# A hybrid decoder layer on eight cores: two history tiles brought in as three pieces of 2, 2 and 4 channel blocks

## The chip, the cores and the metric

One Trainium2 chip, all eight cores. Every core runs the same program on its own 128 prompt tokens and one sample token. The metric is device time of the slowest core in microseconds (us); the profile is that of core 7, the slowest of its execution. Engines are named as in the profile: PE (TensorE), DVE (VectorE), ACT (ScalarE), POOL (GpSimd), SP (SyncE, which here only issues transfers).

## What is computed

One decoder layer in float32. The part that matters here is the input projection of the tokens before a core's own chunk: keys, values and gates of up to 896 history tokens, from which the recurrent state ahead of the chunk is built.

```python
hn = rmsnorm(x, g_mix)
proj = jnp.einsum('btd,dc->btc', hn, w_in)          # D_MODEL = 1024 channels
k = proj[..., W:2*W] * dh**-0.5                     # W = 512
v = proj[..., 2*W:3*W]
gates = proj[..., 4*W:4*W+2*H] + b_gate             # H = 4 heads
h_cell, C1, n1, m1 = mlstm_chunkwise(q, k, v, gates[..., :H], gates[..., H:], C0, n0, m0, chunk)
...
x = x + mix @ w_out                                 # mix: heads and pooled channels
h2 = rmsnorm(x, g_ffn)
x = x + (silu(h2 @ w_gate) * (h2 @ w_up)) @ w_down  # 2816 wide
y = rmsnorm(x, g_final)
```

## The kernel before

**The first stage.** The history lies in 7 tiles of 128 tokens (`x_hist`, tile j in buffer j % 3 of `xh_raw`), each of 8 channel blocks k of 128 x 128. The weights of keys, values and gates lie in 8 chunks `w_kv[k]` of 128 x 1032 words (516 KB), chunk k for channel block k. TensorE multiplies in a rounded format, so each operand is split in a rounded part and the rest: ACT writes `kv_hi` (line 580, function `hi`), DVE writes `kv_lo` (line 732, function `lo`); for a history tile ACT writes part 0 of `xh_mov` (line 587, `hist_hi`; line 591, `first_hi`) and POOL part 1 by a subtraction (line 506, `hist_lo`; line 511). DVE's `lo` reads the chunk and `kv_hi`; POOL's subtraction reads the raw tile and its rounded part.

**TensorE.** After 14 warm-up products of a constant, `kv_tokens((0, 1), range(KT))` (line 1166) works off tiles 0 and 1 together: for each k, for each of the two tiles, three terms (rounded x rounded, rest x rounded, rounded x rest) of three products each. So a group of nine products stands for one channel block of one tile: the profile shows it as a row of six with `kv_hi` and a row of three with `kv_lo`. Tiles 2 to 6 and the core's own chunk follow one by one, with all their weights already split. After that come the projections of the own tokens, the attention-like part, the output projection (line 1315), gate and up projection (line 1087) and down projection (line 1372), all with one pass of weights streamed from memory.

**What the products of k wait for.** Semaphores that count: `w_hi` and `w_lo` (weight chunk k rounded, rest made), `first_hi` and `first_lo` (channel blocks 0 and 1 of tiles 0 and 1, `K1 = 2`), and at k = 2 `xh_lo`, the other six blocks of the tile. Tile 2 also waits for `k_evac`: ACT's copy of tile 0's keys out of the accumulator (line 603), since tile 2 uses the same bank.

**What sets the order.** Each engine has its program written out by hand. SP issues transfers in the order of its program (lines 413 to 461): `load_first` (128 KB), `load_chunk`, `load_hist` (384 KB for tiles 0 and 1). ACT works strictly in the order of its program: a rounding that waits for its transfer holds all that stands behind it. The code of the order:

```python
load_first(0); vecs; load_first(1); load_chunk(1)      # SP
load_hist(0); load_chunk(2); load_hist(1)
for j in range(3, J_Q): load_chunk(j)
...
hi(1); hist_hi(0); hist_hi(1)                          # ACT
for j in range(2, J_Q): hi(j)
```

Chunk 0 comes in two halves that ACT itself issues. Behind the eight chunks come tile 2, the gate weights, the own tokens `x_own` and the constants; on ACT the square of the own tokens (line 621), on DVE its sum, then on ACT the square of tile 0 (line 599) and the key copies (line 603).

Of the kernel before, what the change touches and what calls it, by code (L numbers as in the profile page):

```python
# [19 lines left out]
F32 = mybir.dt.float32  # L20
F32R = mybir.dt.float32r
ACT = mybir.ActivationFunctionType
# [30 lines left out]
def spans(cols):  # L53
# [20 lines left out]
K1 = 2  # L74
# [12 lines left out]
    "pool_set": "ones_set*2 half_set rows_zeroed first_lo*2 ubuf_first own_xn_lo",  # L87
    "pool_second": "v_tok_one s_decayed win1 win2 win3 win4 h_rstd s_rstd",
    "act_norm": "tables first_hi*2 own_sq wg_hi*2 own_std own_xn_hi hist_std",
# [20 lines left out]
def trunk_program():  # L110
# [165 lines left out]
    with ExitStack() as ctx:  # L276
# [19 lines left out]
        first_in = [sem(f"first_in{i}") for i in range(2)]  # L296
# [110 lines left out]
        def _(sp):  # L407
            def load_hist(j):
                if j >= 3:
                    sp.wait_ge(xh_lo, j - 2)  # L410
                    sp.wait_ge(xh_sq, j - 2)
                ks = slice(K1 if j < 2 else 0, KT)
                sp.dma_start(xh_raw[:, j % 3, ks], x_hist_d[j, :, ks]).then_inc(xh_in[j % 3], 16)

            def load_first(j):

                sp.dma_start(xh_raw[:, j, 0:K1], x_hist_d[j, :, 0:K1]).then_inc(first_in[j], 16)

# [30 lines left out]
            load_first(0)  # L449
            sp.dma_start(vecs[:], vecs_d).then_inc(vecs_in, 16)  # L450
            load_first(1)
            load_chunk(1)
            load_hist(0)
            load_chunk(2)
            load_hist(1)
            for j in range(3, J_Q):
                load_chunk(j)
# [38 lines left out]
        def _(pool):  # L496
# [5 lines left out]
            def hist_lo(j):  # L502

                pool.wait_ge(xh_hi, j + 1)
                ks = slice(K1 if j < 2 else 0, KT)
                pool.tensor_tensor(xh_mov[j % 3][:, 1, ks], xh_raw[:, j % 3, ks], xh_mov[j % 3][:, 0, ks].bitcast(F32),  # L506
                                   ALU.subtract).then_inc(xh_lo, 1)

            for j in range(2):
                pool.wait_ge(*at("first_hi", j + 1))  # L510
                pool.tensor_tensor(xh_mov[j][:, 1, 0:K1], xh_raw[:, j, 0:K1], xh_mov[j][:, 0, 0:K1].bitcast(F32), ALU.subtract)\
                    .then_inc(ev["first_lo"], 1)
# [60 lines left out]
        def _(act):  # L573
# [8 lines left out]
            def hist_hi(j):  # L582
                act.wait_ge(xh_in[j % 3], 16 * (j // 3 + 1))
                if j >= 3:
                    act.wait_ge(kv_done, j - 2)
                ks = slice(K1 if j < 2 else 0, KT)
                act.activation(xh_mov[j % 3][:, 0, ks], xh_raw[:, j % 3, ks], ACT.Copy).then_inc(xh_hi, 1)  # L587

            def first_hi(j):
                act.wait_ge(first_in[j], 16)  # L590
                act.activation(xh_mov[j][:, 0, 0:K1], xh_raw[:, j, 0:K1], ACT.Copy).then_inc(ev["first_hi"], 1)
# [17 lines left out]
            first_hi(0)  # L609
# [3 lines left out]
            first_hi(1)  # L613
            hi(1)
            hist_hi(0)
            hist_hi(1)
            for j in range(2, J_Q):
                hi(j)
# [463 lines left out]
        def _(pe):  # L1082
# [53 lines left out]
            def kv_tokens(tiles, ks, begin=True, end=True):  # L1136

                terms = ((0, kv_hi), (1, kv_hi), (0, kv_lo))
                for i, k in enumerate(ks):
# [5 lines left out]
                    for j, x, w in order:  # L1145
                        head = x == 0 and w is kv_hi
                        if head:
                            if j < 2 and k == 0:
                                pe.wait_ge(*at("first_hi", j + 1))
                            elif j == HT:  # L1150
                                pe.wait_ge(*at("own_xn_lo"))
                            elif j < 2 and k == K1 or j >= 2 and first:
                                pe.wait_ge(xh_lo, j + 1)
                            if j == 0 and k:
                                pe.wait_ge(w_hi, k + 2)
                            if first and j >= 2:
                                pe.wait_ge(k_evac, min(j, HT) - 1)
                                pe.wait_ge(v_evac, min(j, HT) - 1)
# [318 lines left out]
```

## Time and profile before

| | us |
|---|---|
| median of 3 runs | 289.22 (288.87 to 289.36) |
| the profiled execution's own time | 289.06 |
| its span on core 7, first to last instruction | 287.5 |
| spans of the eight cores | 284.1 to 287.5 |
| TensorE busy on core 7 | 274.9 (96% of the span), 2127 products |
| ACT, POOL, DVE busy on core 7 | 64.2, 38.3, 103.5 |

The span is what the trace shows; the time of the execution is 1.56 us longer (289.06 - 287.5). Busy time of TensorE is the sum over its products, whose ends are modelled; the start of a row of products, and the bracket behind it with the idle time before it and what ended it, are what to read.

### The profile page before, as it was taken

How to read it: one execution, taken by the hardware profiler on the slowest of the kernel's cores; microseconds unless marked ns; L12 is line 12 of the kernel's file. 1: busy time of each engine (PE TensorE's matmuls, PEld its weight loads, DVE VectorE, ACT ScalarE, POOL GpSimd, SP SyncE). 2: the span in 40 equal slices, each digit the busy share in tenths (PEclk: the TensorE clock that was granted, in tenths of full speed). 3: DMA queues.
4: the chain of work that ended last, by engine and by line, in shares of the span. 5: the costliest groups of instructions: out<-in, count | busy, mean ns of one | idle time of the engine just before them, and what ended most of it. 6: DMA issues, size and time to landing. Idle time of an engine off the chain costs nothing.

```text
span 287.5 us, 5617 instructions; the slowest of 8 cores (284.1 to 287.5 us)
## 1 busy us (share of the span) xinstructions
PE 274.9 (96%) x2127; PEld 262.4 (91%) x2127; DVE 103.5 (36%) x227; ACT 64.2 (22%) x127; POOL 38.3 (13%) x42
## 2 busy tenths in 40 slices
PE   7759999999999999999999999999999999999991
PEld 8549999999999879999999999999999999999990
DVE  0346357663618439142852133222222222000003
ACT  2476123332402501000314241000000002110101
POOL 2241132533000006102312100000000000010100
PEclk9998999999999999999999999999999999999997
DMA  6995202248042003999999999999999999920001
GB/s 143 309 327 195 73 2 74 74 136 304 2 146 73 0 2 88 215 324 348 337 340 351 178 87 306 300 339 345 332 347 326 272 336 347 327 104 0 2 0 74
DMA packets 18098, 56.70 MB, mean 197 GB/s; under 512 B 3348, under 2 KB 3608, under 8 KB 18072
## 3 DMA queue, kind: packets, MB, share of 16 engines
q1 hardware_dynamic: 17632, 55.29, 62.7%
q10 hardware_dynamic: 440, 1.06, 1.7%
q8 instruction: 17, 0.28, 0.4%
q14 instruction: 9, 0.07, 0.1%
HBM read 55.22 MB, written 1.12 MB: 196 GB/s over the span
## 4 chain that ended last, share of the span: by engine, by line
PE 91%; DMA 4%; DVE 1%; SPq 1%; ACT 1%; issue 1%; DVEq 0%; ACTq 0%
PE ps L1087 35%; PE ps L1166 30%; PE ps L1372 14%; PE ps L1315 5%; DMA xh_raw<-x_hist 4%; PE ps L1246 2%; DVE kv_lo L732 1%; ACT kv_hi L580 0%; PE ps L1096 0%; PE ps L1173 0%; SPq L441 0%; DVE rstd L1074 0%; PE ps L1304 0%; PE ps L1273 0%; PE ps L1265 0%
## 5 line engine op out<-in xcount | busy, mean ns | idle before, releaser
L1166 PE MATMUL ps<-kv_hi,xh_mov 128*128 128x512 f32 x336 | 64.1, 326 | 3.7 <-ACT kv_hi L580 3.3
L1166 PEld LDWEIGHTS ps<-kv_hi,xh_mov 128*128 128x128 f32 x336 | 52.8, 192 | 9.6 <-issue 4.7
L1087 PE MATMUL ps<-xn,more 128*128 128x129 f32 x446 | 50.6, 274 | 0.0
L1087 PEld LDWEIGHTS ps<-xn,more 128*128 128x128 f32 x446 | 50.2, 191 | 0.0
L1166 PE MATMUL ps<-kv_lo,xh_mov 128*128 128x512 f32 x168 | 36.0, 324 | 1.1 <-DVE kv_lo L732 1.1
L1166 PEld LDWEIGHTS ps<-kv_lo,xh_mov 128*128 128x128 f32 x168 | 28.1, 191 | 3.9 <-issue 1.4
L1087 PE MATMUL ps<-xn,ring 128*128 128x129 f32 x256 | 28.9, 274 | 0.0
L1087 PEld LDWEIGHTS ps<-xn,ring 128*128 128x128 f32 x256 | 28.7, 191 | 0.0
L1372 PE MATMUL ps<-hid,more 128*128 128x129 f32 x236 | 26.7, 274 | 0.0
L1372 PEld LDWEIGHTS ps<-hid,more 128*128 128x128 f32 x236 | 26.5, 191 | 0.0
L1063 DVE TENSOR_TENSOR gu<-ps,rstd 128x258 f32<-128x258 f32 x22 | 9.4, 426 | 43.4 <-PE ps L1087 43.3
L506 POOL TENSOR_TENSOR xh_mov<-xh_raw,xh_mov 128x1024 fp32r<-128x1024 f32 (+1 forms) x7 | 17.0, 2428 | 33.7 <-ACT xh_mov L587 33.7
L712 ACT ACTIVATE sig<-gu 128x129 f32<-128x129 f32 x22 | 6.9, 312 | 64.4 <-DVE gu L1063 64.4
L732 DVE SCALAR_TENSOR_TENSOR kv_lo<-ring,vecs_sb,kv_hi 128x1032 fp32r<-128x1032 f32 (+2 forms) x9 | 10.8, 1237 | 16.6 <-ACT kv_hi L580 16.5
L1087 PE MATMUL ps<-hn,ring 128*128 128x129 f32 (+1 forms) x128 | 16.1, 283 | 0.0
L1087 PEld LDWEIGHTS ps<-hn,ring 128*128 128x128 f32 x128 | 15.4, 191 | 0.0
L1072 DVE TENSOR_TENSOR x_own_sb<-ps,x_own_sb 128x129 f32<-128x129 f32 x8 | 2.3, 292 | 36.0 <-PE ps L1372 36.0
L760 DVE TENSOR_REDUCE hist_ssq<-sq 128x128 f32<-128x1024 f32 x7 | 14.0, 2002 | 2.1 <-PE ps L1173 1.9
L1315 PE MATMUL ps<-mix,more 128*128 128x129 f32 x128 | 14.6, 275 | 0.0
L1315 PEld LDWEIGHTS ps<-mix,more 128*128 128x128 f32 x128 | 14.4, 191 | 0.0
L1372 PE MATMUL ps<-hid,ring 128*128 128x129 f32 x116 | 13.1, 274 | 0.0
L1372 PEld LDWEIGHTS ps<-hid,ring 128*128 128x128 f32 x116 | 13.0, 191 | 0.0
(225 smaller groups left out, 251.1 us busy)
## 6 DMA issues: line engine op xcount, KB each, us to landing
more<-w_gu SPq DMA_DIRECT2D x28, 512.0 KB, 18.7
ring<-w_gu SPq DMA_DIRECT2D x16, 512.0 KB, 19.3
more<-w_down SPq DMA_DIRECT2D x11, 512.0 KB, 17.6
ring<-w_quo SPq DMA_DIRECT2D x8, 512.0 KB, 5.1
more<-w_out SPq DMA_DIRECT2D x8, 512.0 KB, 15.6
ring<-w_kv SPq DMA_DIRECT2D x7, 516.0 KB, 13.1
xh_raw<-x_hist SPq DMA_DIRECT2D x5, 512.0 KB, 3.7
ring<-w_down SPq DMA_DIRECT2D x5, 512.0 KB, 19.4
```

Of the source, the lines that this page charges most:

```text
L506: pool.tensor_tensor(xh_mov[j % 3][:, 1, ks], xh_raw[:, j % 3, ks], xh_mov[j % 3][:, 0, ks].bitcast(F32), ALU.subtract).then_inc(xh_lo, 1)
L712: act.activation(sig[:, f % 2, :], gu[:, f % 2, 0, :], ACT.Sigmoid).then_inc(sig_done, 1)
L732: dve.scalar_tensor_tensor(out=kv_lo[:, j, cols_], in0=raw_chunk(j)[:, cols_], scalar=vec("g_mix", j), in1=kv_hi[:, j, cols_].bitcast(F32) ...
L760: dve.tensor_reduce(hist_ssq[:, j % 2, :], sq_h.rearrange("p k t -> p t k"), AX.X, ALU.add).then_inc(xh_ssq, 1)
L1063: dve.tensor_tensor(gu[:, s], ps[:, b:b + 2, 0:N], across(rstd2[:], 2), ALU.mult).then_inc(gu_norm, 1)
L1072: dve.tensor_tensor(own(n), ps[:, DOWN_BANK[n], 0:N], own(n), ALU.add).then_inc(x_final, 1)
L1087: ins = pe.matmul(out, w[:, i, :], mov(k), start=begin and i == 0, stop=end and i == len(ks) - 1)
L1166: ins = pe.matmul(out, tokens(j, x, k), c(w[:, k]), start=first and head, stop=last and w is kv_lo)
L1246: ins = pe.matmul(nv[:, h // 2, h % 2, :], k_hist[:, j, h * P:(h + 1) * P], v_hist[:, j, h, :], start=j == 0, stop=j == HT - 1)
L1315: ins = pe.matmul(ps[:, OUT_BANK[n], 0:N], w[:, k, :], mix[:, k, :], start=begin and k == ks[0], stop=end and k == ks[-1])
L1372: ins = pe.matmul(out, w[:, f - a, :], hid[:, f, :], start=f == 0, stop=f == FT - 1)
```

## The change

The first two tiles, each fetched before as blocks 0 to 1 and 2 to 7, are fetched, rounded and subtracted as blocks 0 to 1, 2 to 3 and 4 to 7. The second pieces are issued right behind weight chunk 1, the last pieces behind chunk 3 (the fourth of eight), and ACT's and POOL's programs follow that order. TensorE's products stand as before; at k = 2 they now wait for the second piece and at k = 4 for the last.

```diff
-K1 = 2
+FIRST_K = ((0, 2), (2, 4))
+REST_K = 4
...
-            def load_first(j):
-
-                sp.dma_start(xh_raw[:, j, 0:K1], x_hist_d[j, :, 0:K1]).then_inc(first_in[j], 16)
+            def load_first(j, piece):
+
+                ks = slice(*FIRST_K[piece])
+                sp.dma_start(xh_raw[:, j, ks], x_hist_d[j, :, ks]).then_inc(first_in[j][piece], 16)
...
-            load_first(0)
+            load_first(0, 0)
             sp.dma_start(vecs[:], vecs_d).then_inc(vecs_in, 16)
-            load_first(1)
+            load_first(1, 0)
             load_chunk(1)
+            load_first(0, 1)
+            load_first(1, 1)
+            load_chunk(2)
+            load_chunk(3)
             load_hist(0)
-            load_chunk(2)
             load_hist(1)
-            for j in range(3, J_Q):
+            for j in range(4, J_Q):
                 load_chunk(j)
...
-            for j in range(2):
-                pool.wait_ge(*at("first_hi", j + 1))
-                pool.tensor_tensor(xh_mov[j][:, 1, 0:K1], xh_raw[:, j, 0:K1], xh_mov[j][:, 0, 0:K1].bitcast(F32), ALU.subtract)\
-                    .then_inc(ev["first_lo"], 1)
+            for piece, (a, b) in enumerate(FIRST_K):
+                for j in range(2):
+                    pool.wait_ge(*at("first_hi", 2 * piece + j + 1))
+                    pool.tensor_tensor(xh_mov[j][:, 1, a:b], xh_raw[:, j, a:b], xh_mov[j][:, 0, a:b].bitcast(F32), ALU.subtract)\
+                        .then_inc(ev["first_lo"], 1)
...
-            first_hi(1)
+            first_hi(1, 0)
             hi(1)
+            first_hi(0, 1)
+            first_hi(1, 1)
+            hi(2)
+            hi(3)
             hist_hi(0)
             hist_hi(1)
-            for j in range(2, J_Q):
+            for j in range(4, J_Q):
                 hi(j)
...
-                            elif j < 2 and k == K1 or j >= 2 and first:
+                            elif j < 2 and k == FIRST_K[1][0]:
+                                pe.wait_ge(*at("first_lo", 2 + j + 1))
+                            elif j < 2 and k == REST_K or j >= 2 and first:
                                 pe.wait_ge(xh_lo, j + 1)
```

SP's transfers before, from the second tile's first piece on (`xh_raw<-x_hist` is a piece of a tile, `ring<-w_kv` a weight chunk, the size behind it words per partition):

```order
L417 DMA xh_raw<-x_hist 128x256
L441 DMA ring<-w_kv 128x1032
L413 DMA xh_raw<-x_hist 128x768
L441 DMA ring<-w_kv 128x1032
L413 DMA xh_raw<-x_hist 128x768
L441 DMA ring<-w_kv 128x1032 x5
L413 DMA xh_raw<-x_hist 128x1024
```

And the same stretch now:

```order
L419 DMA xh_raw<-x_hist 128x256
L443 DMA ring<-w_kv 128x1032
L419 DMA xh_raw<-x_hist 128x256 x2
L443 DMA ring<-w_kv 128x1032 x2
L414 DMA xh_raw<-x_hist 128x512 x2
L443 DMA ring<-w_kv 128x1032 x4
L414 DMA xh_raw<-x_hist 128x1024
```

Ahead of chunk 2 stood one piece of 768 words per partition and now stand two of 256; ahead of chunk 3 stood two of 768 and now stand the same two of 256. The rest of 512 words each has moved behind chunk 3; ahead of chunk 4 the sum is as before.

ACT's roundings before, from chunk 1 on, with what each waits for (`ring_in2` is the landing of chunk 2, `xh_in0` and `xh_in1` those of the last pieces of tiles 0 and 1):

```order
L580 ACTIVATE kv_hi<-ring,vecs_sb 128x1032 [waits ring_in1]
L587 ACTIVATE xh_mov_91<-xh_raw 128x768 [waits xh_in0]
L587 ACTIVATE xh_mov_92<-xh_raw 128x768 [waits xh_in1]
L580 ACTIVATE kv_hi<-ring,vecs_sb 128x1032 [waits ring_in2]
L580 ACTIVATE kv_hi<-ring,vecs_sb 128x1032 [waits ring_in3]
L580 ACTIVATE kv_hi<-ring,vecs_sb 128x1032 [waits ring_in4]
```

And now (`first_in0_1` and `first_in1_1` are the landings of the second pieces):

```order
L586 ACTIVATE kv_hi<-ring,vecs_sb 128x1032 [waits ring_in1]
L598 ACTIVATE xh_mov_91<-xh_raw 128x256 [waits first_in0_1]
L598 ACTIVATE xh_mov_92<-xh_raw 128x256 [waits first_in1_1]
L586 ACTIVATE kv_hi<-ring,vecs_sb 128x1032 [waits ring_in2]
L586 ACTIVATE kv_hi<-ring,vecs_sb 128x1032 [waits ring_in3]
L593 ACTIVATE xh_mov_91<-xh_raw 128x512 [waits xh_in0]
L593 ACTIVATE xh_mov_92<-xh_raw 128x512 [waits xh_in1]
L586 ACTIVATE kv_hi<-ring,vecs_sb 128x1032 [waits ring_in4]
```

Between chunk 1 and chunk 2 stand two small roundings in place of two large ones, and the large remainder stands between chunk 3 and chunk 4. POOL has two subtractions more, in the same order as ACT's roundings.

## Rows read from the trace of the kernel before

**Rows 1.** The page: shares of the chain that ended last, by engine.
```profile
PE 91%; DMA 4%; DVE 1%; SPq 1%; ACT 1%; issue 1%; DVEq 0%; ACTq 0%
```

**Rows 2.** Span and mean granted TensorE clock of three cores.
```profile
core 3: 284.1 us, clock 0.991
core 4: 284.6 us, clock 0.990
...
core 7: 287.5 us, clock 0.988
```

**Rows 3.** Timeline of core 7, PE: start, duration, products, [idle before <- what ended it].
```profile
15.42 0.63 PE L1166 MATMUL ps<-kv_lo,xh_mov 128*128 128x512 f32 x3
18.34 1.17 PE L1166 MATMUL ps<-kv_hi,xh_mov 128*128 128x512 f32 x6 [2.29 <-ACT kv_hi L580]
20.36 0.73 PE L1166 MATMUL ps<-kv_lo,xh_mov 128*128 128x512 f32 x3 [0.84 <-DVE kv_lo L732]
...
28.10 1.10 PE L1166 MATMUL ps<-kv_hi,xh_mov 128*128 128x512 f32 x6
...
38.03 1.13 PE L1166 MATMUL ps<-kv_hi,xh_mov 128*128 128x512 f32 x6
```

**Rows 4.** Timeline of core 7, ACT.
```profile
16.31 0.84 ACT L587 ACTIVATE xh_mov<-xh_raw 128x768 fp32r<-128x768 f32 x1 [3.20 <-DMA xh_raw<-x_hist]
17.06 4.38 ACT L580 ACTIVATE kv_hi<-ring,vecs_sb 128x1032 fp32r<-128x1032 f32 x4
22.69 1.16 ACT L580 ACTIVATE kv_hi<-ring,vecs_sb 128x1032 fp32r<-128x1032 f32 x1 [1.25 <-DMA ring<-w_kv]
24.91 1.16 ACT L580 ACTIVATE kv_hi<-ring,vecs_sb 128x1032 fp32r<-128x1032 f32 x1 [1.06 <-DMA ring<-w_kv]
...
31.21 1.06 ACT L599 ACTIVATE sq<-xh_raw 128x1024 f32<-128x1024 f32 x1 [2.12 <-DVE own_rstd L793]
```

**Rows 5.** The chain that ended last, core 7: start, duration, what.
```profile
3.39 0.58 SPq L441
4.02 12.21 DMA xh_raw<-x_hist
...
18.30 1.92 DVE kv_lo L732
```

**Rows 6.** Timeline of core 7, POOL.
```profile
17.30 1.82 POOL L506 TENSOR_TENSOR xh_mov<-xh_raw,xh_mov 128x768 fp32r<-128x768 f32 x1 [1.83 <-ACT xh_mov L587]
```

**Rows 7.** Stretches of core 7: engines' busy times, granted clock, DMA share, GB/s.
```profile
12.00:16.00 4.00, 3.30 (x19) 2.69 (x18) 1.29 (x1) 1.11 (x2) 2.21 (x1) 1.00 1.01 344
...
22.00:24.00 2.00, 2.00 (x8) 1.71 (x8) 1.87 (x3) 1.16 (x1) 0.00 (x0) 0.50 0.96 310
```

**Rows 8.** The same view of core 3, one stretch.
```profile
22.00:24.00 2.00, 2.00 (x15) 1.79 (x14) 1.82 (x2) 1.30 (x2) 0.00 (x0) 1.00 0.92 307
```

**Rows 9.** Timeline of core 3, PE, its wait at channel block 2.
```profile
16.02 1.17 PE L1166 MATMUL ps<-kv_hi,xh_mov 128*128 128x512 f32 x6 [0.51 <-ACT kv_hi L580]
```

**Rows 10.** Timeline of core 4, PE: first products, channel block 2, tile 2.
```profile
8.65 3.90 PE L1166 MATMUL ps<-kv_hi,xh_mov 128*128 128x512 f32 x12 [1.71 <-ACT kv_hi L580]
...
15.86 0.64 PE L1166 MATMUL ps<-kv_lo,xh_mov 128*128 128x512 f32 x3
...
18.68 0.71 PE L1166 MATMUL ps<-kv_lo,xh_mov 128*128 128x512 f32 x3 [0.86 <-DVE kv_lo L732]
...
34.77 1.13 PE L1166 MATMUL ps<-kv_hi,xh_mov 128*128 128x512 f32 x6
```

**Rows 11.** Timeline of core 3, ACT: the first and last of seven key copies.
```profile
32.97 0.60 ACT L603 ACTIVATE k_hist<-ps 128x512 f32<-128x512 f32 x1 [1.86 <-PE ps L1166]
...
93.73 0.60 ACT L603 ACTIVATE k_hist<-ps 128x512 f32<-128x512 f32 x1 [0.29 <-PE ps L1166]
```

**Rows 12.** The same two of core 7.
```profile
36.87 0.60 ACT L603 ACTIVATE k_hist<-ps 128x512 f32<-128x512 f32 x1 [4.60 <-PE ps L1166]
...
97.63 0.60 ACT L603 ACTIVATE k_hist<-ps 128x512 f32<-128x512 f32 x1 [0.29 <-PE ps L1166]
```

More of the change, by code:

```diff
@@ L86 @@
 STEPS = {
-    "pool_set": "ones_set*2 half_set rows_zeroed first_lo*2 ubuf_first own_xn_lo",
+    "pool_set": "ones_set*2 half_set rows_zeroed first_lo*4 ubuf_first own_xn_lo",
     "pool_second": "v_tok_one s_decayed win1 win2 win3 win4 h_rstd s_rstd",
-    "act_norm": "tables first_hi*2 own_sq wg_hi*2 own_std own_xn_hi hist_std",
+    "act_norm": "tables first_hi*4 own_sq wg_hi*2 own_std own_xn_hi hist_std",
     "act_gates": "gates_rows row_abs row_exp row_ln f_abs f_exp f_ln hist_w g_row em_row s_exp",
@@ L295, in trunk_program @@
         xh_in = [sem(f"xh_in{i}") for i in range(3)]
-        first_in = [sem(f"first_in{i}") for i in range(2)]
+        first_in = [[sem(f"first_in{j}_{i}") for i in range(len(FIRST_K))] for j in range(2)]
         ring_in = [sem(f"ring_in{i}") for i in range(NSLOT)]
@@ L411, in load_hist @@
                     sp.wait_ge(xh_sq, j - 2)
-                ks = slice(K1 if j < 2 else 0, KT)
+                ks = slice(REST_K if j < 2 else 0, KT)
                 sp.dma_start(xh_raw[:, j % 3, ks], x_hist_d[j, :, ks]).then_inc(xh_in[j % 3], 16)
-            def load_first(j):
-                sp.dma_start(xh_raw[:, j, 0:K1], x_hist_d[j, :, 0:K1]).then_inc(first_in[j], 16)
+            def load_first(j, piece):
+                ks = slice(*FIRST_K[piece])
+                sp.dma_start(xh_raw[:, j, ks], x_hist_d[j, :, ks]).then_inc(first_in[j][piece], 16)
             def source(j):
@@ L504, in hist_lo @@
                 pool.wait_ge(xh_hi, j + 1)
-                ks = slice(K1 if j < 2 else 0, KT)
+                ks = slice(REST_K if j < 2 else 0, KT)
                 pool.tensor_tensor(xh_mov[j % 3][:, 1, ks], xh_raw[:, j % 3, ks], xh_mov[j % 3][:, 0, ks].bitcast(F32),
                                    ALU.subtract).then_inc(xh_lo, 1)
-            for j in range(2):
-                pool.wait_ge(*at("first_hi", j + 1))
-                pool.tensor_tensor(xh_mov[j][:, 1, 0:K1], xh_raw[:, j, 0:K1], xh_mov[j][:, 0, 0:K1].bitcast(F32), ALU.subtract)\
-                    .then_inc(ev["first_lo"], 1)
+            for piece, (a, b) in enumerate(FIRST_K):
[3 more added lines that the diff above has]
+                        .then_inc(ev["first_lo"], 1)
             for j in range(4):
@@ L585, in hist_hi, with first_hi @@
                     act.wait_ge(kv_done, j - 2)
-                ks = slice(K1 if j < 2 else 0, KT)
+                ks = slice(REST_K if j < 2 else 0, KT)
                 act.activation(xh_mov[j % 3][:, 0, ks], xh_raw[:, j % 3, ks], ACT.Copy).then_inc(xh_hi, 1)
-            def first_hi(j):
-                act.wait_ge(first_in[j], 16)
-                act.activation(xh_mov[j][:, 0, 0:K1], xh_raw[:, j, 0:K1], ACT.Copy).then_inc(ev["first_hi"], 1)
+            def first_hi(j, piece):
+                act.wait_ge(first_in[j][piece], 16)
+                ks = slice(*FIRST_K[piece])
+                act.activation(xh_mov[j][:, 0, ks], xh_raw[:, j, ks], ACT.Copy).then_inc(ev["first_hi"], 1)
             def hist_square(j):
@@ L608, in _ @@
             act.activation(warm[:], eps[:], ACT.Sqrt).then_inc(ev["tables"], 1)
-            first_hi(0)
+            first_hi(0, 0)
             act.wait_ge(vecs_in, 16)
```

## Prediction, made before the changed kernel was run

> **What bounds the kernel now.** The page's chain comes first: 91% of it is TensorE [rows 1], so the time is products plus whatever keeps TensorE from them. Its waits come next; the long ones lie in tiles 0 and 1, and the timeline of PE on core 7 shows them [rows 3]. Channel block 1 ends with three products at 15.42. The six of block 2 start only at 18.34, after 2.29 us of idle time that ACT's `kv_hi` ends, and its three products with `kv_lo` wait another 0.84 us for DVE. Then there is a second loss: around 22 to 24 us the granted clock is 0.50, the lower level of 1.2 GHz, though nothing is waited for [rows 7]. On core 3 the wait at block 2 was 0.51 us [rows 9] and the clock in the same stretch is 1.00, that is 2.4 GHz [rows 8]. So what fell with the longer idle time is the clock, and its cost goes with that idle time.
>
> Why was `kv_hi` of chunk 2 late? ACT's timeline tells it [rows 4]: ACT stood still for 3.20 us until tile 1's large piece landed at 16.31, rounded it, and only then turned to chunk 2 at 17.06. Chunks 2 to 5 then went through in one row of four without a wait, so chunk 2 had long been there. The transfer that all waited for was issued at 4.02 and took 12.21 us [rows 5].
>
> Does a gain there reach the end? Cores 3 and 7 answer it. Their first key copy starts at 32.97 and 36.87, their last at 93.73 and 97.63 [rows 11, 12]: the 3.90 us that core 3 was ahead are still 3.90 us sixty microseconds later. Their spans differ by 3.4 us [rows 2], so of 3.9 us some 0.5, an eighth, is given back in the rest.
>
> **The change part by part.**
>
> *The queue ahead of chunk 2.* Before, chunk 2 and both 384 KB pieces had to land; now chunk 2 and two of 128 KB: 512 KB (0.524 MB) less. At the 344 GB/s of this stretch [rows 7] that is 1.5 us; at the 310 GB/s of the other, 1.7 us. The large piece landed by 16.31; so chunk 2, now last of what block 2 needs, by 14.6 to 14.8. The bounds: if two small pieces cost the queue as much as two large ones, 16.3; if DVE's and ACT's work were all that counted, block 2 would not wait at all, which is the same in effect as 14.7. I take 14.7. Two issues more on SP cost 0.58 us each [rows 5] and are hidden behind transfers that land ten microseconds after they are issued.
>
> *ACT.* Between chunk 1 and chunk 2 it now rounds two small pieces, each less than the 0.84 us of a large one [rows 4]; they land ahead of chunk 2, while ACT would otherwise wait. Then 1.16 us for chunk 2 [rows 4]: ready at 14.7 + 1.2 = 15.9. TensorE comes free for block 2 at 15.42 + 0.47 = 15.89 (a group of nine takes 9.93 / 7 = 1.42 us from 28.10 to 38.03 on core 7 [rows 3], a third of it for the three). So the 2.29 us go, to within a few tenths.
>
> *DVE and POOL.* The `kv_lo` that TensorE waited 0.84 us for took 1.92 us [rows 5]: it began at 18.30, while POOL's subtraction ran from 17.30 to 19.12 [rows 6]. Now POOL's two small subtractions are over before chunk 2 is rounded, and the large remainders come behind chunk 3. So `kv_lo` of chunk 2 begins at 15.9 without POOL beside it and is needed after the six products, two thirds of 1.42, at 16.84. Its duration alone is 1.1 (1.92 less the 0.82 of overlap) to 1.9, a wait of 0.2 to 1.0; I take 0.3, near the lower end, since nothing overlaps, against 0.84. The Trainium skill, page "SBUF — State Buffer", section "SBUF: two separate sides", says that VectorE and GpSimd share one port pair as an exclusive lock, held for a whole instruction. The 1.92 us beside the overlap agree; by that rule one remainder of POOL could hold back a later `kv_lo` for its whole length, which is bounded by the 1.82 us of the larger piece [rows 6].
>
> *The remainders, needed at block 4.* TensorE reaches block 4 four groups after 15.89, at 21.6. The remainders and chunk 3 are together as many bytes as before ahead of chunk 4, which was rounded third of the four that began at 17.06 [rows 4], from about 19.2. Roundings of the remainders (under 0.84 us each) fall before that. POOL's two, at most 1.82 us each, begin at about 18 and end by 21.7; the first tile's is needed at 21.6 and was ready at 20, the second tile's at 23.0. `kv_lo` of chunk 4, if POOL holds it until 21.7, ends by 23.0, against 22.5: 0.5 us at the worst, nothing if the remainders take two thirds of the larger piece, as their size says.
>
> *The clock.* If block 2 does not wait, nothing like the idle time of 2.29 us is left, and the stretch at the lower level should go. On core 7 it cost what is left of the total below: 5.1 - 2.3 - 0.8 = 2.0 us, the refill of the pipeline after two stops included.
>
> *The sum on each deciding core.* From block 2 on there are 12 groups of nine to tile 2. At 1.414 us (core 4 had 11 in a row at that pace, ending at 34.77 [rows 10]) that is 17.0 us. Core 7: 15.89 + 17.0 = 32.9, 5.1 us before 38.03 [rows 3]; with the 0.3 for `kv_lo` 33.2, 4.8 earlier, or 4.2 at the end after the eighth given back: a span of 287.5 - 4.2 = 283.3. Core 4: its first products came late, at 8.65, and took 3.90 us for twelve [rows 10], so its block 1 ends later than core 7's; at block 2 it waited little, then 0.86 us for `kv_lo`. 15.86 + 0.47 + 17.0 = 33.3 against 34.77: 1.4 us, 1.3 at the end, a span of 284.6 - 1.3 = 283.3. Core 3, at 284.1, ends at 282.8 if it gains as much as core 4; the other five lay between core 4 and core 7, and I assume of them that they waited and gain as core 7 does. So a core that started late is now as slow as any. Slowest span 283.3; with the 1.56 us outside the span (289.06 - 287.5) 284.9. The profiled execution lies 0.16 us under the median of the runs. I predict **284.9 us**, 1.5% under 289.22; 0.2% is about what a measurement of this kernel can tell from no change.
>
> *What is late next.* Tile 2 may not start before ACT has copied tile 0's keys, and ACT stands behind the square of tile 0, which begins at 31.21 and takes 1.06 [rows 4]: a chain from the landing of the own tokens that the change does not move. On core 7 the copy can end at 32.27 + 0.60 + 0.1 = 33.0. Tile 2 is now reached at 33.2, so this is hardly a wait, but it is the floor: a finish of tiles 0 and 1 more than 0.2 us earlier would bring nothing.
>
> **The rivals.**
>
> *A late start decides.* A core that has both a late first block, as core 4 here, and a stretch at the lower clock in its first blocks loses up to the 2.0 us above and block 2's gain does not touch it. For it: the stretch depends on when the first transfers land, and eight cores draw. Against: core 4 was such a core and still ended 2.9 us before core 7. Price: 1 to 2 us on the forecast, 286 to 287.
>
> *Each transfer costs the queue a fixed time besides its bytes.* Chunks 6 and 7 were taken up at 22.69 and 24.91 [rows 4], 2.22 us apart for 516 KB, where 344 GB/s would make 1.54. If the other 0.7 us were a fixed cost, two transfers more make chunk 4 1.4 us later: rounded by 19.2 + 1.4 + 1.2 = 21.8, against 21.6, a wait of 0.2: 285.1, hardly another result. If all 2.22 were fixed, chunk 4 would be rounded at 24.8, 3.2 us late: 288.1. That is the far end, since bytes do cost time. The Trainium skill, page "DMA: Bandwidth & Descriptors", section "Anatomy of one DMA — SWDGE (gpsimd) path", speaks against this change more strongly: about 2 us fixed per transfer, measured on another issuing path. An estimate by that figure: chunk 4 comes 4 us later, block 4 waits 2.8 us, and the sum is 287.7. The 2.22 us of a whole chunk speak against it.
>
> *Nothing comes of it.* If the small pieces land as late as the large one did, at about 16.3, chunk 2 is rounded at about 17.9 instead of 18.2, TensorE waits as before, and the clock falls as before: 288.5 to 289.2. For it: the large pieces took 12.21 us from issue, ten times what their bytes need. Against: that was the queue ahead of them.
>
> *Slower.* ACT's two small roundings stand ahead of chunk 2 and hold it strictly. It decides from the point at which the second one lands after 16.3: with a rounding as long as a large one, chunk 2 then starts later than at 17.06. A second piece delayed once more by 512 KB at 344 GB/s and rounded like a large one would cost 1.5 us behind that point: 290.7. For it speaks only that no row here shows a piece of 256 words in the middle of a full queue.
>
> *The weights behind give it back.* The later stages stream weights; a TensorE that is 4 us earlier could run out of them. Given back whole, that is the old 289.1. Against: core 3 was 3.9 us earlier and lost 0.5 of it, and that is in the sum; a second eighth would make 285.4.
>
> **How the numbers follow.** Forecast 0.68, a late start 0.15, a fixed cost that is nearly the whole 0.05, weights behind 0.03, nothing 0.05, slower 0.04. The range: below, without a late start core 7's floor is left, about 284.7, and if the first transfers of every core land well, some 1.4 less (the spans lie 3.4 us apart [rows 2]), 283.3; above, the late start's 287. 283.3 to 287.0 leaves out about 0.15. Faster by over 0.2%: 0.92; within: 0.04; slower: 0.04.
>
> **What will show it.** On core 7 and its like, the six products of block 2 follow block 1 with no bracket of over 0.5 us; ACT rounds chunk 2 two microseconds earlier, at about 14.7; the granted clock is 1.00 from 16 to 26 us; tile 2 starts at 33 rather than 38. Among the slowest cores is one whose first products come late. Wrong would be: ACT standing before `xh_mov` until 16 again; a new bracket at block 4 by POOL or DVE; a bracket at tile 2 ended by ACT's key copy of over 0.5 us; or spans that fall by much less than the start of tile 2.

## The result, and the profile after

| | before | after |
|---|---|---|
| median of 5 runs each, us | 289.17 (288.17 to 289.36) | 284.35 (284.10 to 285.12) |
| ratio, 95% interval | | 0.9853 (0.9833 to 0.9873) |
| the profiled execution's own time | 289.06 | 285.12 |
| its slowest span | 287.5 (core 7) | 283.6 (core 0) |
| mean of the eight first key copies | 34.58 | 31.22 |

1.5% faster; forecast were 284.9 us and a range of 283.3 to 287.0. The profiled execution is the slowest of the five. Executions in which cores of one die ran at a much lower clock throughout (over 300 us) are left out of all medians, ranges and ratios, here and below.

The page's chain, against [rows 1]: TensorE has one point more, DMA one less.

```profile
PE 92%; DMA 3%; DVE 1%; ACT 1%; SPq 0%; issue 0%; DVEq 0%; ACTq 0%
```

Spans and mean granted clock, against [rows 2]:

```profile
core 0: 283.6 us, clock 0.991
...
core 4: 281.8 us, clock 0.992
...
core 7: 282.3 us, clock 0.993
```

The cores lie 1.8 us apart, where they lay 3.4 apart before. Core 7, before the slowest, is 5.2 us shorter. Its PE, against [rows 3] (start, duration, rows of products, idle before and what ended it):

```profile
9.57 1.64 PE L1179 MATMUL ps<-kv_hi,xh_mov 128*128 128x512 f32 x9 [0.99 <-ACT xh_mov L598]
...
13.36 0.71 PE L1179 MATMUL ps<-kv_lo,xh_mov 128*128 128x512 f32 x3 [0.21 <-DVE kv_lo L743]
...
14.86 0.63 PE L1179 MATMUL ps<-kv_lo,xh_mov 128*128 128x512 f32 x3
15.33 1.09 PE L1179 MATMUL ps<-kv_hi,xh_mov 128*128 128x512 f32 x6
16.27 0.63 PE L1179 MATMUL ps<-kv_lo,xh_mov 128*128 128x512 f32 x3
...
32.28 1.13 PE L1179 MATMUL ps<-kv_hi,xh_mov 128*128 128x512 f32 x6
```

The lines have moved: 1179 was 1166; on ACT 586 was 580, 593 was 587, 598 was 591, 606 was 599 and 610 was 603. Block 1 ends with the three at 14.86 and block 2 follows at 15.33 with no bracket; its three with `kv_lo` (16.27) have none either. The last wait of tiles 0 and 1 is the 0.21 us at 13.36, in block 1. From block 2 to tile 2 it is 32.28 - 15.33 = 16.95 us for 12 groups. On the other cores the longest bracket at block 2 is 0.21 us (core 6, for `kv_lo`). ACT of core 7, against [rows 4]:

```profile
11.72 0.71 ACT L598 ACTIVATE xh_mov<-xh_raw 128x256 fp32r<-128x256 f32 x2
12.91 1.16 ACT L586 ACTIVATE kv_hi<-ring,vecs_sb 128x1032 fp32r<-128x1032 f32 x1 [0.48 <-DMA ring<-w_kv]
14.53 1.16 ACT L586 ACTIVATE kv_hi<-ring,vecs_sb 128x1032 fp32r<-128x1032 f32 x1 [0.46 <-DMA ring<-w_kv]
16.20 1.32 ACT L593 ACTIVATE xh_mov<-xh_raw 128x512 fp32r<-128x512 f32 x2 [0.51 <-DMA xh_raw<-x_hist]
18.19 2.42 ACT L586 ACTIVATE kv_hi<-ring,vecs_sb 128x1032 fp32r<-128x1032 f32 x2 [0.67 <-DMA ring<-w_kv]
...
29.93 1.06 ACT L606 ACTIVATE sq<-xh_raw 128x1024 f32<-128x1024 f32 x1 [2.15 <-DVE own_rstd L804]
31.12 0.60 ACT L610 ACTIVATE k_hist<-ps 128x512 f32<-128x512 f32 x1
...
91.88 0.60 ACT L610 ACTIVATE k_hist<-ps 128x512 f32<-128x512 f32 x1 [0.29 <-PE ps L1179]
```

From chunk 2 on each rounding is now taken up as its transfer lands, with waits of about half a microsecond, where one wait of 3.20 us stood before. The first key copy (31.12) has no idle time ahead of it, where ACT had waited 4.60 us for TensorE [rows 12]: ACT is just in time now. POOL of core 7, against [rows 6]:

```profile
12.27 2.23 POOL L517 TENSOR_TENSOR xh_mov<-xh_raw,xh_mov 128x256 fp32r<-128x256 f32 x2 [1.97 <-ACT xh_mov L598]
16.98 2.55 POOL L511 TENSOR_TENSOR xh_mov<-xh_raw,xh_mov 128x512 fp32r<-128x512 f32 x2 [2.47 <-ACT xh_mov L593]
```

Both remainders are done at 19.53; block 4 begins four groups after 15.33, at 20.95. And stretches of core 7, against [rows 7] (start and end, length, busy time of PE, PEld, DVE, ACT, POOL, granted clock, DMA share, GB/s):

```profile
12.00:16.00 4.00, 3.79 (x24) 3.29 (x23) 2.85 (x3) 2.75 (x4) 2.23 (x2) 1.00 1.03 331
...
22.00:24.00 2.00, 2.00 (x15) 1.79 (x14) 1.30 (x2) 1.56 (x2) 0.00 (x0) 1.00 0.96 300
```

The lower level (1.2 GHz) is gone: 15 products in 22 to 24 us, where there were 8. Before, six of eight cores had a stretch at 0.50 that began between 17 and 21 us; here no core has one before the end.

What remains in front is the start, as PE of core 0, the slowest, shows:

```profile
6.44 1.07 PE L1179 MATMUL ps<-kv_hi,xh_mov 128*128 128x512 f32 x3
8.90 1.64 PE L1179 MATMUL ps<-kv_hi,xh_mov 128*128 128x512 f32 x9 [1.38 <-ACT xh_mov L598]
...
12.24 1.18 PE L1179 MATMUL ps<-kv_hi,xh_mov 128*128 128x512 f32 x6 [0.77 <-ACT kv_hi L586]
```

It waits for tile 1's first piece and for chunk 1, transfers that the change left where they were. That alone does not make it the slowest: of the 1.3 us between its span and core 7's only 0.27 are there when the last stores are issued (278.79 against 278.52); the rest comes behind that, as the last experiments show.

### The profile page after: what moved, and what is told of

The parts are those of the page before. It is cut to its first block, busy times and chain, and to the rows that moved or that the text cites. A ratio compares the mean times of both kernels' runs of the same rounds, so it can differ in the third digit from the quotient of the medians.

```text
span 283.6 us, 5629 instructions; the slowest of 8 cores (281.8 to 283.6 us)
## 1 busy us (share of the span) xinstructions
PE 271.7 (96%) x2127; PEld 259.9 (92%) x2127; DVE 103.2 (36%) x227; ACT 64.6 (23%) x129; POOL 39.5 (14%) x44
## 4 chain that ended last, share of the span: by engine, by line
PE 92%; DMA 3%; DVE 1%; ACT 1%; SPq 0%; issue 0%; DVEq 0%; ACTq 0%
PE ps L1098 36%; PE ps L1179 31%; PE ps L1385 14%; PE ps L1328 5%; DMA ring<-w_kv 3%; PE ps L1259 2%; DVE kv_lo L743 0%; ACT kv_hi L586 0%; PE ps L1107 0%; PE ps L1186 0%; DVE rstd L1085 0%; PE ps L1317 0%; PE ps L1286 0%; PE ps L1278 0%; PE ps L1266 0%
## 5 line engine op out<-in xcount | busy, mean ns | idle before, releaser
L1179 PE MATMUL ps<-kv_hi,xh_mov 128*128 128x512 f32 x336 | 62.8, 322 | 2.3 <-ACT xh_mov L598 1.4
L1179 PEld LDWEIGHTS ps<-kv_hi,xh_mov 128*128 128x128 f32 x336 | 51.7, 188 | 7.7 <-issue 2.9
L511 POOL TENSOR_TENSOR xh_mov<-xh_raw,xh_mov 128x1024 fp32r<-128x1024 f32 (+1 forms) x7 | 16.1, 2301 | 25.7 <-ACT xh_mov L593 25.7
L1328 PEld LDWEIGHTS ps<-mix,more 128*128 128x128 f32 x128 | 14.4, 191 | 0.0
L1385 PE MATMUL ps<-hid,ring 128*128 128x129 f32 x116 | 13.1, 274 | 0.0
```

Source lines behind the costliest of these rows:

```text
L1179: ins = pe.matmul(out, tokens(j, x, k), c(w[:, k]), start=first and head, stop=last and w is kv_lo)
L1328: ins = pe.matmul(ps[:, OUT_BANK[n], 0:N], w[:, k, :], mix[:, k, :], start=begin and k == ks[0], stop=end and k == ks[-1])
L1385: ins = pe.matmul(out, w[:, f - a, :], hid[:, f, :], start=f == 0, stop=f == FT - 1)
```

## The experiments

The theory: block 2 waited because ACT had to round two large pieces ahead of chunk 2, the clock fell with that wait, and both are gone because what stands ahead of chunk 2 is now small, on ACT and in the queue. Rivals: only the place in ACT's order counts, not the size or order of the transfers; or only the transfers count; or the clock falls for another reason than the wait. Then: what sets the slowest core now?

**Only ACT's order** (kernel before, chunk 2 rounded between the two large pieces).

```diff
             hist_hi(0)
+            hi(2)
             hist_hi(1)
-            for j in range(2, J_Q):
+            for j in range(3, J_Q):
```

> The kernel before, with one line of ACT's program moved: chunk 2 is rounded ahead of tile 1's large piece instead of behind it. Transfers and pieces are as before. If what counts is the landing of the large pieces (my reading), block 2 of tile 0 starts at about 15.9 on a core like 7, but block 2 of tile 1 then waits for the large piece, its rounding and POOL's subtraction, until about 19, a wait of some 1.7 us instead of 2.3 and 0.8; the time falls part of the way, to 286 to 287.5 us. If ACT's order alone were the cause (rival), this gives the whole gain: 284.1 to 285.1 us. If neither matters, 289.2.

Measured: 286.3 us (285.83 to 286.6), ratio 0.9913 (0.9896 to 0.9930), as the theory expected. PE of core 7:

```profile
15.04 1.17 PE L1167 MATMUL ps<-kv_hi,xh_mov 128*128 128x512 f32 x6 [0.27 <-ACT kv_hi L580]
...
18.11 1.19 PE L1167 MATMUL ps<-kv_hi,xh_mov 128*128 128x512 f32 x6 [0.97 <-POOL xh_mov L506]
```

On core 7 the 2.29 us and the stretch at the lower level that followed them are gone with one rounding moved; seven cores wait 0.96 or 0.97 us and core 0 waits 0.86 for POOL's remainder of tile 1 instead. So ACT's order alone is worth some 2.5 of the 4.2 us, and the pieces and their places the rest.

Why the order alone does so much shows in the kernel before: chunk 2 had landed before tile 1's large piece. On core 7 it was issued at 3.39 [rows 5] (KB, then us from issue to landing):

```profile
ring<-w_kv SPq DMA_DIRECT2D x1, 516.0 KB, 11.9
```

That is 15.3 us, 1.8 ahead of its rounding at 17.06 [rows 4]. In the mean of the eight cores chunk 2 landed at 13.1 us and the large piece at 14.4.

**The remainders ahead of chunk 2** (changed kernel; three pieces, but all of both tiles ahead of chunk 2 in the queue).

```diff
-            load_chunk(2)
-            load_chunk(3)
             load_hist(0)
             load_hist(1)
-            for j in range(4, J_Q):
+            for j in range(2, J_Q):
```

> The changed kernel with its three pieces and ACT's and POOL's new order, but the last pieces issued ahead of chunk 2, so that the same bytes as in the kernel before stand ahead of chunk 2. If the bytes ahead of chunk 2 are what counts, chunk 2 lands about when the large piece did (14 to 16.3 by core), TensorE waits 1 to 1.6 us for its rounding at block 2, the kv_lo of chunk 2 is not held by POOL, and the clock may or may not fall: 285.7 to 287.5 us. If the small pieces and ACT's order alone are the cause (rival), nothing is lost: 284.1 to 285.1 us.

(What the expectation calls the same bytes as before stood ahead of chunk 2's rounding there; in the queue, 384 KB of them stood behind chunk 2.)

Measured: 286.47 (286.19 to 287.57), 0.9928 (0.9899 to 0.9956): about half of the gain lost, within the expected range. PE of core 7, then of core 0, then a stretch of core 0:

```profile
16.44 1.17 PE L1177 MATMUL ps<-kv_hi,xh_mov 128*128 128x512 f32 x6 [1.62 <-ACT kv_hi L584]
```

```profile
16.32 1.48 PE L1177 MATMUL ps<-kv_hi,xh_mov 128*128 128x512 f32 x6 [1.96 <-ACT kv_hi L584]
```

```profile
17.00:19.00 2.00, 2.00 (x8) 1.62 (x7) 1.26 (x2) 1.95 (x3) 0.13 (x1) 0.50 1.03 306
```

The wait is back, and on core 0, where it was longest, the lower clock follows it (284.6 us, the slowest). On core 3 it does not, after a wait almost as long:

```profile
15.57 1.18 PE L1177 MATMUL ps<-kv_hi,xh_mov 128*128 128x512 f32 x6 [1.85 <-ACT kv_hi L584]
```

```profile
18.00:20.00 2.00, 2.00 (x15) 1.84 (x14) 1.20 (x2) 2.00 (x3) 1.86 (x2) 1.00 0.96 266
```

So the length of a wait alone does not tell whether the clock falls; what else decides is open. The run also gives the price of bytes in the queue: ACT, which waits for the landing in both kernels, takes up chunk 2 at 14.71 us (mean of the eight cores; 14.27 to 15.22) against 12.82 in the changed kernel (11.93 to 13.28). 512 KB more ahead of it cost 1.89 us.

**Two pieces of four** (changed kernel, blocks 0 to 3 as one first piece).

```diff
-FIRST_K = ((0, 2), (2, 4))
+FIRST_K = ((0, 4),)
```

(The second pieces' transfers, roundings and the wait at block 2 go with it.)

> The changed kernel with two pieces of 4 and 4 blocks in place of three of 2, 2 and 4: the first four blocks of both tiles are fetched and rounded at the start, the rest behind chunk 3 as now. 256 KB more stand ahead of chunk 1 and 128 KB more ahead of the first products of either tile. If the queue works by bytes, blocks 0 and 1 come 0.5 to 1 us later and block 2 does not wait: 284.8 to 286 us. If each transfer had a price of its own that matters (rival), two transfers fewer make it no slower than the changed kernel: 284.1 to 284.6 us.

Measured: 285.79 (285.45 to 286.0), 0.9893 (0.9874 to 0.9912). PE of core 4, the slowest, and a stretch of it:

```profile
8.31 1.10 PE L1173 MATMUL ps<-kv_hi,xh_mov 128*128 128x512 f32 x3 [2.08 <-ACT kv_hi L584]
11.15 2.82 PE L1173 MATMUL ps<-kv_hi,xh_mov 128*128 128x512 f32 x9 [1.73 <-ACT xh_mov L596]
```

```profile
12.00:14.00 2.00, 2.00 (x9) 1.81 (x8) 1.13 (x1) 0.77 (x1) 0.42 (x1) 0.50 1.00 283
```

Nothing is lost at block 2. Larger first pieces move the wait to block 0, and there too the lower level follows the idle time (cores 3, 4 and 7). The third piece earns its microsecond (0.9893 against 0.9853) at the start.

**Filling the wait** (kernel before, with eight products of a constant ahead of block 2's).

```diff
+                            if j == 0 and k == 2:
+                                for _ in range(FILL):
+                                    pe.matmul(ps[:, 7, 0:P], ones[:], ones[:], start=True, stop=True)
```

> The kernel before with 8 products of a constant into an unused bank, put on TensorE just ahead of the products of block 2, where it waits; nothing else is changed, and the added products are work that the result does not use. They take some 1.8 us of the 2.29 us of waiting on core 7 and delay cores that hardly wait there by up to that. If the stretch at the lower clock comes from the idle time (my reading), the granted clock stays 1.00 from 20 to 24 us on core 7 and tile 2 starts there 1.5 to 2 us earlier, at about 36.3; the slowest span is then 286 or so and the time about 287.6 us. If the clock fell for another reason (rival), nothing changes: 289.2 us and a stretch at 0.50.

Measured: 287.98 (287.24 to 288.3), 0.9964 (0.9949 to 0.9978): faster, with work added. PE of core 7 and of core 1:

```profile
14.56 1.95 PE L1151 MATMUL ps<-ones 128*128 128x128 f32 x16
16.71 1.17 PE L1170 MATMUL ps<-kv_hi,xh_mov 128*128 128x512 f32 x6 [0.20 <-ACT kv_hi L581]
18.73 0.71 PE L1170 MATMUL ps<-kv_lo,xh_mov 128*128 128x512 f32 x3 [0.85 <-DVE kv_lo L733]
```

```profile
17.46 1.18 PE L1170 MATMUL ps<-kv_hi,xh_mov 128*128 128x512 f32 x6 [1.00 <-ACT kv_hi L581]
...
20.20 1.93 PE L1170 MATMUL ps<-kv_hi,xh_mov 128*128 128x512 f32 x6
```

Core 7 waits for the same `kv_hi` as before, but busy, and its clock stays at 1.00 from 16 to 26 us. Only core 1, which waited another microsecond, falls to 0.50 (six products in 1.93 us) and is the slowest. On the other seven cores no stretch at 0.50 follows, where six of eight had one before. So the clock falls with TensorE's idle time, and keeping it up is worth a microsecond (0.0036 of 289), though most of the wait itself stays. This holds without any change of transfers.

**The changed kernel once more**, run beside the kernels that follow, as their measure.

> The changed kernel unchanged, as the measure for the other three of this call: 284.1 to 285.1 us.

Measured: 285.11 (284.95 to 285.42), 0.9863 (0.9843 to 0.9884). PE of core 7, a stretch of it, and PE of core 6:

```profile
8.31 1.10 PE L1179 MATMUL ps<-kv_hi,xh_mov 128*128 128x512 f32 x3 [2.12 <-ACT kv_hi L586]
```

```profile
12.00:13.00 1.00, 1.00 (x6) 0.90 (x5) 0.00 (x0) 0.99 (x1) 0.00 (x0) 0.50 1.01 311
```

```profile
32.88 1.18 PE L1179 MATMUL ps<-kv_hi,xh_mov 128*128 128x512 f32 x6 [1.03 <-DVE v_hist L780]
```

Another draw: the slowest core (7, 283.5) has a late first chunk and the lower clock behind it, and cores 2, 4 and 5 wait 0.60 to 0.71 us at tile 2 for the key copy, core 6 for the copy of the values. Two things seem left, then: the late start and these copies. The remaining runs try to remove them.

**The key copy ahead of the square of tile 0** (changed kernel).

```diff
-            hist_square(0)
             hist_keys(0)
+            hist_square(0)
```

> The changed kernel with ACT's copy of tile 0's keys put ahead of the square of tile 0. In the changed kernel four of eight cores reach tile 2 up to 0.3 us before that copy is done (the floor named in the prediction). If the floor holds back the slowest core (rival), the time falls by 0.2 to 0.5 us, to about 284. My reading is that the slowest core, 0, waits for nothing there (ACT stood still 0.76 us ahead of its copy), so the wait goes on cores 2, 4, 5 and 6 and the time stays within 0.1 us of the changed kernel; the fetch of tile 3, which waits for the square, starts some 1.3 us later and is hidden.

Measured: 284.53 (284.16 to 286.28), 0.9852 (0.9827 to 0.9877). The waits at tile 2 are gone, but the interval overlaps that of the changed kernel beside it: a gain isn't shown. The slowest core of its profile (5, 284.7; the execution took 286.28) had a late start and a clock at 0.50 from 9.7 us for 6.8 us.

**Tile 1's first piece issued by ACT** (changed kernel, between the two halves of chunk 0, so that it comes earlier).

```diff
-            load_first(1, 0)
...
+            act.dma_start(xh_raw[:, 1, 0:FIRST_K[0][1]], x_hist_d[1, :, 0:FIRST_K[0][1]]).then_inc(first_in[1][0], 16)
```

> The changed kernel with the first piece of tile 1 issued by ACT between the halves of chunk 0 instead of by SP behind the vectors. If the place in SP's queue makes it late (it lands at 8.3 on core 0, where TensorE waits 1.38 us for it), it lands 1 us or more earlier and block 0 of tile 1 starts earlier; but block 1 begins only when chunk 1 is rounded (12.1 on core 0), so the time falls only on cores where block 0 ends later than that: 0 to 0.3 us, 284.1 to 284.6. If the first piece alone decided the start (rival), it falls by 0.8 us or more.

Measured: 288.56 (287.9 to 289.21), 0.9980 (0.9967 to 0.9993): missed by 4 us. ACT of core 0, its issues first, and its PE:

```profile
1.50 0.46 ACTq L612 DMA_DIRECT2D xh_raw<-x_hist  x1
1.98 0.45 ACTq L613 DMA_DIRECT2D ring<-w_kv  x1
...
11.61 0.73 ACT L585 ACTIVATE kv_hi<-ring,vecs_sb 128x520 fp32r<-128x520 f32 x1 [5.84 <-DMA ring<-w_kv]
```

```profile
12.48 3.35 PE L1179 MATMUL ps<-kv_hi,xh_mov 128*128 128x260 f32 x11 [5.41 <-ACT kv_hi L585]
```

The second half of chunk 0 and its rounding in the changed kernel, ACT of core 0:

```profile
1.50 0.46 ACTq L613 DMA_DIRECT2D ring<-w_kv  x1
...
5.55 1.34 ACT L586 ACTIVATE kv_hi<-ring,vecs_sb 128x512 fp32r<-128x512 f32 x2 [0.77 <-DMA vecs_sb<-vecs]
```

The second half of chunk 0 was issued 0.48 us later and rounded at 11.61, where both halves had been rounded by 6.9 (5.55 + 1.34). SP, with one issue less ahead of it, had meanwhile issued chunk 1 at 1.96. Issue to landing of the two, on core 0:

```profile
ring<-w_kv SPq DMA_DIRECT2D x1, 516.0 KB, 9.3
ring<-w_kv ACTq DMA_DIRECT2D x1, 260.0 KB, 9.5
```

So the half landed at 11.5, 0.2 us behind the whole of chunk 1, and on the other cores 0.2 to 1.4 us behind it. The piece itself did come earlier, as intended (6.7 us against 8.2 in the mean of the eight cores). TensorE then idles for 5.41 us, and the lower clock follows on all eight cores. One issue more on ACT undid nearly the whole change.

**Chunk 1 rounded in two parts**, the first with a count of its own, so that its keys can be multiplied earlier (changed kernel).

```diff
-                parts = (slice(0, W), slice(W, KV)) if j == 0 else (slice(0, KV),)
+                parts = (slice(0, W), slice(W, KV)) if j < 2 else (slice(0, KV),)
...
+                            if j == 0 and k == 1 and head and part == 1:
+                                pe.wait_ge(w_hi, 4)
```

> The changed kernel with ACT's rounding of chunk 1 done in two parts, as chunk 0's is, so that the key products of block 1 can start when the first 512 columns are rounded. On the cores whose block 1 waits for that rounding (0.77 us on core 0, 0.82 on core 3) it starts some 0.5 us earlier, and with the slowest core among them the time falls by 0.2 to 0.5 us, to 283.8 to 284.2. If these cores only run into the next wait, the key copy at tile 2 (rival), it falls by less than 0.1.

Measured: 284.85 (284.71 to 285.25), 0.9855 (0.9836 to 0.9873); not the gain that was expected. PE of core 2:

```profile
13.17 0.72 PE L1181 MATMUL ps<-kv_lo,xh_mov 128*128 128x512 f32 x3 [0.45 <-DVE kv_lo L743]
...
33.33 1.18 PE L1181 MATMUL ps<-kv_hi,xh_mov 128*128 128x512 f32 x6 [1.07 <-DVE v_hist L780]
```

What is won at block 1 is waited for again: for `kv_lo` there, and at tile 2.

**Both of these together** (rounding in two parts, key copy first).

> The changed kernel with both edits that each gave little: chunk 1 rounded in two parts, keys of tile 0 copied ahead of its square. The rounding in two parts ran into the copy of the keys at tile 2 (0.45 and 0.68 us on two cores), which the other edit takes out of the way. Theory (the two only help together): 283.9 to 284.5, and no bracket over 0.5 us at tile 2 by the key copy; the values of tile 0, which VectorE copies out, may still hold it. Rival (each gains nothing): 284.5 to 285.1, with DVE's v_hist as the new bracket at tile 2.

Measured: 284.95 (284.71 to 285.75), 0.9860 (0.9830 to 0.9890): no gain, the time of the rival. Its sign did not come: no core of the profile waits at tile 2, neither for the key copy nor for `v_hist`. So the waits there could be removed and the time did not move.

**More warm-up products**: 18 in place of 14 in the changed kernel; 18 and 22 with the key copy first.

```diff
-        WARM_UP = 14
+        WARM_UP = 18
```

> The changed kernel with 18 warm-up products instead of 14. The warm-up of 14 ended at 6.2 to 7.5 us in the two executions of the changed kernel; four more take 0.7 to 1.4 us (a product lasts 0.18 us at the upper pace and 0.35 at the lower one), so it ends at about 7 to 8.5. Theory (what is left on the slowest cores is a late start that lets the clock fall): less idle time ahead of the first products, the stretch at 0.50 from 9 to 14 us goes from most cores, and the slowest core, which had it in one of two executions, gains up to 1: 284.0 to 284.8, with no core held by more than its own start. Rival (idle time between the first pieces of the tiles counts, not ahead of them, so the warm-up can't help): stretches at 0.50 from 9 to 11 us remain in one to three cores, 284.4 to 285.1. Second rival (the warm-up itself delays the first products): first products on cores that began at 6.4 begin later by 0.7 us or more, and 285.2 or more.

> The same 18 warm-up products, and the keys of tile 0 copied ahead of the square of tile 0. With that copy out of the way an earlier end of tiles 0 and 1 reaches tile 2. Theory (late start and the copy are the two things left): no bracket at tile 2 by the key copy, no stretch at 0.50 before 16 us, 283.7 to 284.4. Rival (what is gained in front is lost behind, at the landing of the last store or in the draw of the first transfers): 284.4 to 285.1, not to be told from the key copy moved alone (284.53) nor from the changed kernel.

> 22 warm-up products, keys of tile 0 ahead of its square. The warm-up now ends at about 7.7 to 9.5 us, later than the first chunk is there on most cores. Theory: the first products are then held by the warm-up and not by a transfer, by up to 1.5 us on the cores that could begin at 6.4; since chunk 1 arrives no earlier, part of it is caught up while they would have waited for tile 1's first piece or chunk 1. Slowest core 284.2 to 285.2, no stretch at 0.50 before 16 us. If it is as fast as with 18 or faster, the first products were not worth having early at all, because TensorE had to wait for what follows in any case.

Measured: 285.07 (284.93 to 285.41), 0.9860 (0.9828 to 0.9891); 285.0 (284.3 to 285.88), 0.9859 (0.9827 to 0.9891); and 285.04 (284.36 to 285.4), 0.9861 (0.9826 to 0.9897). (A constant product takes 0.24 us at the upper level by the filler's row, 1.95 us for eight, and not the 0.18 of the expectation.) The early stretches at 0.50 did go: of all core spans of kernels with the changed order and 14 warm-up products, 20 of 192 had a mean clock of 0.989 or less, with 18 or 22 products 2 of 136. (In the profiles only cores with such a stretch show so low a mean.) The median did not move. So a clock that falls at the start is not what holds the median at 284.4 to 285.1, and my theory of what is left falls with that. With 22 products all starts were alike; spans of two cores, the shortest and one of the longest:

```profile
core 5: 282.1 us, clock 0.993
core 6: 282.7 us, clock 0.991
```

Here the first key copies lie between 30.55 and 31.18 us, with the last as much as 1.67 us earlier than in the second execution of the changed kernel (32.85). The last issue of stores is earlier by the same 1.67 (280.26 to 278.59), but the execution is only 0.71 us shorter (285.07 to 284.36), and the medians are alike. The rest went behind the issue of the last stores. In the kernel before (core 7), in the changed one (core 0), and with 22 products (core 6):

```profile
284.27 0.95 SPq L446 DMA_DIRECT2D y<-y_out  x2
```

```profile
278.79 0.95 SPq L448 DMA_DIRECT2D y<-y_out  x2
```

```profile
278.59 0.95 SPq L448 DMA_DIRECT2D y<-y_out  x2
```

From there to the end of the span it is 287.5 - 284.27 = 3.23 us, 283.6 - 278.79 = 4.81, and 282.7 - 278.59 = 4.11. Over the cores of an execution this rest is 4.24 us in the mean where the eight issues lie within 0.63 us (22 products), 4.07 within 0.78 (the changed kernel), and at most 3.82 in the twelve other profiles, where they lie further apart; 3.28 within 1.96 us (18 products). That cores which store together store longer fits this, but among the twelve there is no such order (3.21 and 3.73 us in the two where the issues lie 3.9 us apart); it is a pattern over profiles, each core's times count from its own first instruction, and no run tested it.

## Why the prediction was right, point by point

- *ACT's place in the order and the queue.* Right, both count: ACT's order alone gives 0.9913, the small pieces with all of both tiles ahead of chunk 2 in the queue 0.9928, the whole change 0.9853.
- *512 KB less, 1.5 to 1.7 us.* Right as a mean: the last large piece was taken up at 14.51 us (mean of eight cores), chunk 2 now at 12.82, 1.69 earlier; putting 512 KB ahead of chunk 2 again cost 1.89. But only 128 KB of it was taken from the queue ahead of chunk 2, whose own landing moved from 13.1 to 12.7 us in the mean; the other 384 KB held it back through ACT's order. On core 7 the step to 14.7 was wrong: chunk 2 was taken up at 12.91. The 16.31 of [rows 4] from which I subtracted was the latest of eight cores, 1.8 us behind their mean; a late draw is not a property of the core, and it did not come again there.
- *`kv_lo` of chunk 2.* Forecast a wait of 0.3, measured none on core 7. That POOL is done before chunk 2 is rounded was wrong: its two subtractions took 2.23 us together and ran to 14.50, beyond the rounding, and this `kv_lo` took 1.42 us beside the end of them. The next one, without POOL, took 1.29, inside the bounds of 1.1 to 1.9.
- *Remainders and block 4.* Right: done 1.4 us ahead of it.
- *A fixed cost per transfer.* Fell: chunk 4, with the same bytes ahead of it in two transfers more, landed at 18.1 and 18.3 us in the two executions of the changed kernel (means of eight cores), and at 17.7, 18.4 and 18.3 in three with the transfers of the kernel before (itself, ACT's order alone, filler). The Trainium skill, page "DMA: Bandwidth & Descriptors", section "Anatomy of one DMA — SWDGE (gpsimd) path", gives about 2 us fixed for a transfer on another path; by an estimate from it chunk 4 would have come 4 us later, and these means differ by 0.6 at most. Transfers that stand in a queue here don't add such a cost.
- *The clock, 2.0 us on core 7.* Right in kind, shown by the filler and by core 0 with the remainders ahead of chunk 2, and in size: from block 2 to tile 2 it took 38.03 - 18.34 = 19.69 us before; less the wait of 0.84 and the 16.95 of the changed kernel, 1.90 are left.
- *Tile 2 at 33.2 on core 7.* 32.28, 0.92 early: 0.56 since block 1 ended earlier (its last row starts at 14.86 against 15.42), 0.3 for `kv_lo`, the rest pace.
- *The slowest span, 283.3.* 283.6 in the profiled execution and 283.0 in the mean of the five; the time outside it 1.52 us in place of 1.56. That it came so close is partly luck. The two cores that the sum worked out, 7 and 4, ended at 282.3 and 281.8, each more than a microsecond early. Core 0, of which I assumed that it gains the 4.2 us of core 7 (281.7), gained 2.3 and was the slowest.
- *An eighth given back in the rest.* Wrong in kind, and near in number by luck. Nothing is given back in proportion: core 7's first key copy is 5.75 us earlier (36.87 to 31.12), and so are its last (97.63 to 91.88) and the issue of its last stores (284.27 to 278.52); core 0's first copy and last issue are both 2.85 earlier. Behind that issue each of the two then loses 0.55 us, where an eighth would be 0.7 and 0.4; the other six lose 0.03 to 0.79. Cores 3 and 7 of [rows 2, 11, 12] had shown the same thing: their 0.5 us lay behind the issue of the last stores.
- *The floor at tile 2.* Right in place, too small: 0.24 us on core 6 in the first execution, 0.6 to 1.0 on four cores in the second. Three of these are brackets of over 0.5 us by the key copy, which the prediction had named as a sign of being wrong; the fourth is by the copy of the values, which it had not named. Removing them gained nothing that the runs show.
- *A late start decides*, with 0.15, came in single executions. In the first of the changed kernel core 0, the slowest, was no late starter: its first products stand at 6.44. In the second core 7 was one, with the lower level behind it. With the key copy first one execution paid the price named, 1.75 us above its median (286.28 against 284.53). But no execution of the changed kernel took more than 285.42, and making the starts alike gained nothing.

## What to carry to other kernels

An engine that works strictly in order should take up first what its consumer needs first, so see what had already landed while it waited; where a transfer comes in ahead of that only because it was written as one, split it and send the rest behind. A wait of TensorE costs its idle time and may cost as much again in clock (1.90 us behind 2.29 and 0.84 on core 7), so price both. Before the slowest core's timeline is taken as a base, see where its landings stand among the eight: part of what makes it the slowest is a draw, and it is the mean that a change moves.

## What was not expected of the hardware

- A half chunk issued 0.48 us later, now level with a 516 KB transfer of another engine, landed 5.6 us later on core 0 (11.5 against 5.9) and 3.8 in the mean of the eight. It came in just behind that transfer on every core. That fits an order of transfers by time of issue over both engines, in which the half chunk had just lost its place; no run tested it. The Trainium skill, page "DMA: Bandwidth & Descriptors", section "Issuing engines are not separate DMA queues", says that transfers of both engines run on the same DMA engines and interleave; the two landings 0.2 us apart on core 0 agree.
- Eight constant products (x16 in the row, since each counts twice; 1.95 us) put into a wait made the kernel 1 us faster.
- The time from the last store's issue to the end is 3.0 to 4.8 us for the same store, and longest where the cores end together. Its cause is open.
